# Weighing gathered V rows one at a time on TensorE instead of in pairs

## The diff under test

Rows are weighed singly: at each slot TensorE waits for one row and issues its two halves (`n = 0, 1`) on one quarter. Before, it waited at every second slot for two rows of neighbouring quarters and issued first half of both, then second half of both.

```diff
@@ -1820,8 +1820,8 @@
                     g, p = divmod(i * TOPK + k - LAG, TOPK)
                     if k == 2 and 0 <= i < TURNS:
                         turn_coef(i)
-                    if g >= 0 and p % 2:
-                        weigh(g, (p - 1, p))
+                    if g >= 0:
+                        weigh(g, (p,))
                     if i + 3 < TURNS:
                         if 5 <= k < 9 and in_round(i + 3):
                             query_products(i + 3, range(2 * k - 10, 2 * k - 8))
```

## The program it belongs to

```python
def peer(h, w_pq, sub_keys, u_tab, v_tab):
    ...
    def one_block(args):
        xb, e, g = args                                   # 128 tokens, 8 heads * 16 experts each
        a = jax.nn.gelu(jnp.einsum('bqd,bqkd->bqk', xb, u_tab[e]), approximate=False)
        return jnp.einsum('bqk,bqkd->bqd', g * a, v_tab[e])

def reference(...):
    for l in range(DEPTH):
        ...
        mix = jnp.concatenate([o_mla, o_conv, o_swa], axis=-1) @ w_o[l]
        x = layer_norm(DN_ALPHA * x + (1.0 + gt1) * mix, g_ln1[l], b_ln1[l])
        h = x * (1.0 + sc2) + sh2
        y = peer(h, w_pq[l], sub_keys[l], u_tab[l], v_tab[l])
        x = layer_norm(DN_ALPHA * x + (1.0 + gt2) * y, g_ln2[l], b_ln2[l])
    return x
```

## Where the time went without the edit

| | |
|---|---|
| time, median of 3 runs | 1676.99 us (1674.88 to 1682.53) |
| the profiled execution | 1677.85 us, span 1676.1 us |
| TensorE matmul busy | 1193.0 us (71%) |
| VectorE busy | 1039.2 us (62%) |
| GpSimd busy | 979.5 us (58%) |
| ScalarE busy | 388.0 us (23%) |
| DMA moved | 662.88 MB, mean 395 GB/s |
| chain that ended last | DMA 50%, DVE 16%, PE 15%, POOL 8%, issue 6% |

### One profiled run, no edit

One profiled execution on the slowest core, in us unless ns is written; L12 is line 12 of the kernel. 1 busy time (PEld: TensorE's weight loads), 2 busy tenths in 40 slices (PEclk: granted clock), 3 DMA queues, 4 the chain that ended last, 5 costly groups with the idle time before them and its releaser, 6 DMA issues.

```text
span 1676.1 us, 15371 instructions
## 1 busy us (share of the span) xinstructions
PE 1193.0 (71%) x4668; PEld 463.1 (28%) x4668; DVE 1039.2 (62%) x3054; ACT 388.0 (23%) x916; POOL 979.5 (58%) x1044
## 2 busy tenths in 40 slices
PE   6987568799665769788765768889766666575555
PEld 2444222454111223353221223355211121121111
DVE  0432666687646676675656676676756686777752
ACT  1333112461300030552130021563220021010000
POOL 2000465676656666576566657666766667677773
PEclk7998879999877789999887879999977787777789
DMA  9998999999999999999999999999999999999996
GB/s 372 401 390 322 405 409 408 407 408 387 400 408 409 406 409 408 408 408 397 408 405 409 400 370 398 407 390 341 409 407 409 406 387 408 409 409 409 409 410 256
DMA packets 189555, 662.88 MB, mean 395 GB/s; under 512 B 21474, under 2 KB 21827, under 8 KB 189474
## 3 DMA queue, kind: packets, MB, share of 16 engines
q0 software_dynamic: 148240, 538.63, 81.3%
q1 hardware_dynamic: 41234, 123.27, 19.0%
HBM read 660.78 MB, written 1.05 MB: 395 GB/s over the span
## 4 chain that ended last, share of the span: by engine, by line
DMA 50%; DVE 16%; PE 15%; POOL 8%; issue 6%; ACT 3%; SPq 2%; DVEq 0%; POOLq 0%; ACTq 0%
DMA ring<-in_u_tab,uidx 30%; DMA ring<-in_v_tab,vidx 16%; DVE ring L1323 7%; PE y L1797 6%; POOL ring L681 4%; POOL ring L694 4%; PE qb L1737 2%; DMA wo<-in_w_ada 2%; SPq L519 1%; PE m L1688 1%; DVE junk L1299 1%; PE m L1605 1%; DVE eidf L1301 1%; DMA win<-in_w_in 1%; PE m L1490 1%
## 5 line engine op out<-in xcount | busy, mean ns | idle before, releaser
L1797 PE MATMUL y<-ring,place 128*32 128x512 f32 x2048 | 628.2, 742 | 386.1 <-DMA ring<-in_v_tab,vidx 353.4
L1323 DVE SCALAR_TENSOR_TENSOR ring<-ring,hp 128x1024 f32<-128x1024 f32 x512 | 619.8, 1216 | 415.2 <-DMA ring<-in_u_tab,uidx 403.4
L681 POOL DMA_INDIRECT ring<-in_u_tab,uidx x512 | 486.3, 950 | 475.9 <-DVE ring L1323 267.6
L694 POOL DMA_INDIRECT ring<-in_v_tab,vidx x512 | 483.2, 944 | 169.4 <-issue 142.4
L1797 PEld LDWEIGHTS y<-ring,place 128*32 128x32 f32 x2048 | 126.6, 124 | 725.1 <-issue 722.3
L1737 PE MATMUL qb<-wpq,hT 128*128 128x512 f32 (+1 forms) x272 | 125.3, 604 | 13.3 <-DMA wpq<-in_w_pq 10.2
L1490 PE MATMUL m<-win,hT 128*128 128x480 f32 x186 | 85.3, 601 | 3.3 <-ACT hT L775 2.4
L1737 PEld LDWEIGHTS qb<-wpq,hT 128*128 128x128 f32 x272 | 51.7, 202 | 87.4 <-issue 80.4
L925 ACT ACTIVATE cdiag<-cst,wdT 128x128 f32<-128x128 f32 x186 | 59.7, 390 | 55.9 <-PE m L1688 55.9
L982 ACT ACTIVATE gexp<-best,nbest 128x16 f32<-128x16 f32 x32 | 9.9, 308 | 252.4 <-DVE nbest L1290 252.2
L1632 PE MATMUL m<-wo,hT 128*128 128x512 f32 x112 | 57.4, 641 | 0.0
(11 more groups left out here) (248 smaller groups left out, 1161.7 us busy)
## 6 DMA issues: line engine op xcount, KB each, us to landing
ring<-in_w_ada SPq DMA_DIRECT2D x35, 1024.0 KB, 12.5
wpq<-in_w_pq SPq DMA_DIRECT2D x28, 1024.0 KB, 13.3
win<-in_w_in SPq DMA_DIRECT2D x31, 720.0 KB, 15.3
wo<-in_w_o SPq DMA_DIRECT2D x20, 512.0 KB, 7.5
ring<-in_u_tab,uidx POOLq DMA_INDIRECT x512, 13.6
ring<-in_v_tab,vidx POOLq DMA_INDIRECT x512, 13.8
win<-in_w_ada SPq DMA_DIRECT2D x7, 1024.0 KB, 17.9
wo<-in_w_ada SPq DMA_DIRECT2D x6, 1024.0 KB, 18.9
```

Of the source, the lines that this page charges most:

```text
L681: nc.gpsimd.indirect_dma_start(out=ring[:, n % UR, :], out_offset=None, in_=u_flat, in_offset=bass.IndirectOffsetOnAxis(ap=uidx[:, g % 2, ...
L694: nc.gpsimd.indirect_dma_start(out=ring[:, slot, :], out_offset=None, in_=v_flat, in_offset=bass.IndirectOffsetOnAxis(ap=vidx[:, g % 3, ru ...
L1323: v.scalar_tensor_tensor(ring[:, n % UR, :], ring[:, n % UR, :], 1.0, HP[:, :], ALU.mult, ALU.mult, accum_out=dots[:, g % 2, k:k + 1]).the ...
L1797: e = mm(Y[n][lo:lo + QUAD, :], place[:, g % 2, run_of(k), :], ring[:, V_PLACES[g * TOPK + k][0], n * 512:(n + 1) * 512], start=g % PH == ...
```

## Forecast, written ahead of the run

The DMA engines were taken to bound most of the kernel, with TensorE full in three stretches. Half overlap overruns these by 18 us; a little off for buffers leaves about +15 us: 1692 us, range 1674 to 1728 us.

## Timing with the edit

Run time went up by 2.6%.

The changed kernel takes 1723.17 us (1720.57 to 1725.9), the kernel before in the same comparison 1677.5 us: 45.7 us more, ratio 1.0265, 95% interval 1.0249 to 1.028. Both move the same 662.88 MB, the second at a mean of 386 instead of 395 GB/s.

What follows compares the result with a forecast made beforehand.

Steps and rivals of the forecast that it cites:

- Over most of the two layers the DMA engines bound the kernel; weighing earlier shortens nothing there.: From 901 us DMA engines run at 403 GB/s, TensorE busy 28.62 of 45 us; earlier weighing was to gain nothing.
- The earlier release of V buffers: Part of the faster case (chance 0.10, about 1668 us): each first row frees its buffer about 2.6 us earlier.
- A row alone takes about 1.9 us.: On TensorE, a single row's four records, both halves on one quarter, were expected to take about 1.9 us.
- The rival that records on a 32-column quarter are short by themselves: TensorE records short without overlap, so no time added; about 1668 us with transfer rates partly recovered, chance of faster 0.10.
- No transfer and no instruction is added or removed.: Whole kernel: the change was to move only overlap inside TensorE, leaving the transfers and instructions the same.
- At half, the three run over by 8, 4 and 6 us, together 18; about +15 us.: Full TensorE stretches near 361, 721 and 1126 us: 7.6 us extra each at half overlap, a little off for buffers.
- a pair at 2.85 us everywhere: On TensorE, one row's second half runs beside the next row's first half, so a pair takes 2.85 us.
- that without overlap: Pair 3.8 us, 15 us extra per full stretch; overruns 15, 11 and 13 us, together 39, neighbouring stretches adding.
- Free V buffers absorb a few us of each; what the DMA engines lose while V gathers wait for a buffer is not made up later.: In the three full stretches, free V buffers take a few us of each overrun; lost DMA time stays lost.

## Looking back

### Why the prediction had the direction and the lost overlap, but a third of the size

**The cause.** The change loses 45.7 us because in the stretches where the next block's mixing runs, other TensorE work now stands between two rows of neighbouring quarters, and they no longer run side by side. A row alone takes 1.90 us, as long as two together before (1.91 us). The first five turns of the first three blocks have so much mixing work that the extra fills TensorE, up to 45.00 of 45 us, and the transfers, which set the pace everywhere else, fall there: from 388 to 288 GB/s in the 45 us from 361 us, and from 337 to 260 GB/s in those from 1126 us. With single rows in those turns alone (236 of 512) the kernel took 1721.17 us against 1679.43 us; with single rows in all the others, 1679.1 us. With single rows issued back to back, nothing between, it took 1678.3 us. With pairs kept but laid on one quarter, so that only the overlap was missing, a pair took 3.62 us and the kernel 1727.53 us.

How a late TensorE holds back the transfers can be read from the waits. VectorE waits for attention scores (L1170) and convolution results of TensorE, and multiplies the next U rows (L1323) only behind that wait. GpSimd's next U gather (L681) waits for the buffer that this multiplication frees, and the V gathers (L694) come behind it in GpSimd's program. One such chain in the changed kernel:

```profile
341.07 0.69 DVE L1170 TENSOR_TENSOR rows<-m,cst 128x512 f32<-128x512 f32 x1 [6.55 <-PE m L1549]
...
342.54 1.21 DVE L1323 SCALAR_TENSOR_TENSOR ring<-ring,hp 128x1024 f32<-128x1024 f32 x1
...
344.03 0.94 POOL L681 DMA_INDIRECT ring<-in_u_tab,uidx  x1 [6.00 <-DVE ring L1323]
```

The same waits from 316 to 406 us (us in total, times, longest), in the kernel before and then in the changed one:

```profile
DVE rows L1170 <- PE m L1549: 3.1, 4, 1.7
POOL ring L681 <- DVE ring L1323: 13.5, 16, 2.7
POOL ring L694 <- PE y L1797: 1.3, 1, 1.3
...
DVE rows L1170 <- PE m L1549: 14.0, 6, 6.6
POOL ring L681 <- DVE ring L1323: 31.5, 15, 6.0
POOL ring L694 <- PE y L1797: 1.5, 5, 0.3
```

Over the three holes in the transfer rate (316 to 406, 721 to 811 and 1126 to 1216 us) VectorE's waits for TensorE grow from 26.8 to 78.5 us, GpSimd's waits for U buffers from 45.3 to 87.8 us, and its waits for V buffers only from 2.5 to 4.5 us. VectorE's waits go with the time in every run: 27.2 us with single rows back to back and 26.8 us with single rows outside the mixing turns, neither of which lost time; 80.0 us with single rows in the mixing turns and 79.9 us with pairs on one quarter, which did (with pairs on one quarter the waits for V buffers grew as well, to 19.7 us). No run changes VectorE's order or the U buffers alone, so this link is read from the traces and not tested by itself.

**"Over most of the two layers the DMA engines bound the kernel; weighing earlier shortens nothing there."** Right. With single rows outside the mixing turns TensorE's busy time rose by 131 us (1193.0 to 1323.8) and the time did not change. The earlier release of V buffers brought nothing measurable.

**"A row alone takes about 1.9 us."** Right: 1.90 us. The rival that records on a 32-column quarter are short by themselves falls with it.

**"No transfer and no instruction is added or removed."** Nearly. Both kernels move 662.88 MB and have 4668 matmuls, but 226 of TensorE's separate waits are gone (15371 instructions before, 15145 after). The kernel with single rows back to back also has 15145, and its time is that of the kernel before (1678.3 us).

**"At half, the three run over by 8, 4 and 6 us, together 18; about +15 us."** Here the prediction of 1692 us failed. It took a pair at 2.85 us everywhere, as a middle between full overlap and none. No such middle was seen where both rows had landed: two neighbouring rows take 1.92 us at full clock if nothing stands between them, and 1.90 us each if something does. In the mixing stretches nearly always something did (taps, query products, attention, projections): in the changed kernel every row from 316 to 406 us ran alone. So the case to take was that without overlap. The prediction had priced it, at 15, 11 and 13 us, together 39, and had said that neighbouring stretches would add to it; the measured 1723.17 us lies near the upper end of its range of 1674 to 1728 us. The term that was mis-sized is thus the extra per pair in the full stretches: 0.95 us assumed, 1.9 us measured. What stands between the rows could have been read before: the trace of the kernel before shows taps, query products and projections on both sides of its pairs, and the code says at which slots they are issued.

**"Free V buffers absorb a few us of each; what the DMA engines lose while V gathers wait for a buffer is not made up later."** This step failed too: it took the wrong way from TensorE to the transfers. Waits for V buffers grew by 2 us in the three holes; the gathers waited for U buffers that VectorE freed late, 42.5 us more than before. Nothing was seen to be absorbed either. By the transfer rates the holes cost about 16, 14, and 14 to 19 us, against the 15, 11 and 13 us priced without overlap. That this price comes near is in part luck: it counts how far TensorE falls behind, whichever engine passes that on. It also left out the stretches beside the three: the one from 316 us, busy for 40.17 us before, has mixing of its own and filled to 45.00 us; those from 766 and 1171 us, with 32.49 and 32.82 us busy before, filled up as delayed work moved into them.

On tiles, the Trainium skill says in TensorEngine Tiling (Array Packing), section Key Properties, that different tiles of the array can load weights and multiply in parallel. The trace agrees: 1.92 us for two rows on two quarters, 3.62 us for two on one. The same list says that a change of the tiling mode drains TensorE. No run here shows a cost of that by itself: the kernel whose pairs lie on one quarter changes between the two kinds of matmul as often as the kernel before, and still loses all the time.

### What to carry to other kernels

Matmuls on separate column tiles of the array are worth issuing together: here even 0.40 us of full-array work between two rows turned side by side into one after the other, and the cost was the whole length of the second, 1.9 us. Price such a change by stretches, with the actual neighbours in the engine's instruction stream, not with an average overlap: 276 of 512 rows lost their pairing for nothing, 236 lost it for 42 us. Then ask which engine waits for the delayed results: here it was VectorE, and the buffers that it freed late were not those of the rows that the change touched. A wait for each piece of data was free here (ratio 0.9997) as long as the pieces stayed next to each other in program order.

### What the runs showed of the hardware

Two rows issued as first row, both halves, then second row, both halves, ran as fast (1.92 us) as halves issued alternately (1.91 us), though the two halves of one row do not overlap (1.90 us for one row, 3.62 us for two on one quarter). In the trace two records are in flight from the pair's first 0.1 us on. So the second row's first half did not have to wait for the first row's second half.

In the light stretches the granted clock had no effect on the time. From 901 to 946 us its mean was 0.74, between the levels of 1.2 and 2.4 GHz, with 28.62 us busy in the kernel before, and 1.00, which is 2.4 GHz throughout, with 36.79 us busy where only the rows outside mixing were single; the two kernels took the same time. Busy time at a lower clock is no measure of the work: this line's mean record fell from 742 to 608 ns in the changed kernel at a mean granted clock of 0.965 instead of 0.853.
